# Moving the waits at the seam between the two FFN products, and loading the last residual tiles into four slots

### Which function is being tuned?

```python
h = rms_norm(x, g_pre_ffn[l]) * (1.0 + scale_f) + shift_f
gu = h @ w_ffn_in[l]
g_part, u_part = gu[..., :D_FF], gu[..., D_FF:]
y = (jax.nn.silu(g_part) * u_part) @ w_ffn_out[l]
x = x + gate_f * rms_norm(y, g_post_ffn[l])
```

### Which lines change?

1. SyncE stores the last group of weight sums (w2s) before it waits for the last Winograd weights and issues the first ten loads of the down product; before, it did so behind them.
2. ScalarE waits for all weight sums (w2_sum) ahead of the last Winograd tile's evacuation; before, ahead of the splitting of down step 2. The first three ring slots are rotated, so that step 0 is split into the place of w2t, step 1 into that of raw0 and step 2 into that of wraw.
3. The residual buffer x1r has four tiles in place of eight. Tiles 4 to 7 are loaded into the same places as tiles 0 to 3, each behind the store of the tile that used the place; before, they were loaded at the start of the seventh down product. The two semaphores count even and odd tiles in place of the first and last four.
4. In the plain tiles, the first SiLU comes ahead of the high part of the next weight unit on ScalarE, and the first multiply ahead of that unit's remainder on VectorE.

```diff
-    dn_at = [R0 + 88 * KB, W0, W0 + 16 * KB] + [R0 + 8 * n * KB for n in range(RING - 3)]
+    dn_at = [W0 + 16 * KB, R0 + 88 * KB, W0] + [R0 + 8 * n * KB for n in range(RING - 3)]
...
-    x1r = at("x1r", R0 + 40 * KB, [P, NTOK, D])
+    x1r = at("x1r", R0 + 40 * KB, [P, 4, D])
...
             store_ff(FT - 3, 1, 4 + 2 * (FT - 2))
+            store_w2(KF - 1)
             sp.wait_ge(fs_lo, NPR * NW)
             for m, what in order_of_loads[:10]:
                 load_down(m, what, order_of_loads)
             store_ff(FT - 2, 0, 4 + 2 * (FT - 1))
-            store_w2(KF - 1)
             store_ff(FT - 1, 1, 4 + 2 * FT)
...
                     for t in range(4):
-                        sp.dma_start(x1r[:, t], x1_dram[t]).then_inc(x1r_in[0], 16)
-                if m == 6 * KF and what == "A22":
-                    sp.wait_ge(dn_lo, 2 * 5 * KF)
-                    for t in range(4, NTOK):
-                        sp.dma_start(x1r[:, t], x1_dram[t]).then_inc(x1r_in[1], 16)
-            for t in range(NTOK):
+                        sp.dma_start(x1r[:, t], x1_dram[t]).then_inc(x1r_in[t % 2], 16)
+            for t in range(4):
+                store_tile(t)
+                sp.dma_start(x1r[:, t], x1_dram[t + 4]).then_inc(x1r_in[t % 2], 16)
+            for t in range(4, NTOK):
                 store_tile(t)
...
+            silu_plain(0, 0)
             unit_hi(0)
-            silu_plain(0, 0)
             silu_plain(0, 1)
...
-                if m == 2:
-                    act.wait_ge(w2_sum, 4 * KF)
...
             act.wait_ge(fs_lo, NPR * NW)
+            act.wait_ge(w2_sum, 4 * KF)
             act_pair(NW // 2 - 1, 1, False, {1: 0, 3: 1, 4: 2})
...
+            mult_plain(0, 0)
             unit_lo(0)
-            mult_plain(0, 0)
...
-                dve.wait_ge(x1r_in[t // 4], 64)
+                dve.wait_ge(x1r_in[t % 2], 32 if t < 4 else 64)
...
-                                                   in1=x1r[:, t, hb * NT:(hb + 1) * NT], op0=ALU.mult, op1=ALU.add)\
+                                                   in1=x1r[:, t % 4, hb * NT:(hb + 1) * NT], op0=ALU.mult, op1=ALU.add)\
```

### What did one profiled run look like?

The page is one execution under the profiler, slowest core; times in us unless marked ns, Lnnn a source line. Parts: engine busy times, 40 slices in busy tenths (PEclk is TensorE's granted clock), DMA queues, the critical chain, the costliest instruction groups (busy, mean ns, idle before and its releaser), DMA issues. The chain is left out here.

```text
span 1475.4 us, 19818 instructions
## 1 busy us (share of the span) xinstructions
PE 1408.2 (95%) x6915; PEld 1153.4 (78%) x6923; DVE 982.1 (67%) x1427; ACT 550.8 (37%) x1119; POOL 585.8 (40%) x475
## 2 busy tenths in 40 slices
PE   4899999899999999999999999999999999999998
PEld 2898777777777888888877788888888887788886
DVE  4676777555563656676755686667776664788768
ACT  3721367555454000011333443333333332564543
POOL 0315834333336445334302217777777775000000
PEclk9899999999999999999999999999999999999999
DMA  9400021111302744444222233444444445875763
GB/s 349 138 15 15 23 79 37 58 36 51 114 23 72 196 118 143 112 115 130 86 100 100 86 114 115 133 130 128 133 137 131 132 143 176 296 248 192 252 234 114
DMA packets 174635, 184.63 MB, mean 125 GB/s; under 512 B 15872, under 2 KB 128600, under 8 KB 174048
## 3 DMA queue, kind: packets, MB, share of 16 engines
q1 hardware_dynamic: 168336, 178.87, 38.2%
q10 hardware_dynamic: 6224, 4.77, 1.0%
HBM read 147.94 MB, written 35.68 MB: 124 GB/s over the span
## 5 line engine op out<-in xcount | busy, mean ns | idle before, releaser
L891 POOL TENSOR_TENSOR ws_lo<-s_tmp,ws_hi 128x512 fp32r<-128x512 f32 x76 | 116.4, 1531 | 88.2 <-ACT ws_hi L1167 88.2
L1457 DVE TENSOR_TENSOR pt_lo<-PS,pt_hi 128x512 fp32r<-128x512 f32 (+3 forms) x128 | 74.5, 582 | 97.5 <-ACT pt_hi L1024 97.1
L1893 PE MATMUL PS<-db_hi,da_hi 128*128 128x512 f32 x308 | 120.7, 392 | 5.3 <-DVE sl L1750 5.3
L1893 PE MATMUL PS<-T_hi,ws_hi 128*128 128x512 f32 x320 | 124.5, 389 | 0.0
L1893 PE MATMUL PS<-T_lo,ws_hi 128*128 128x512 f32 x320 | 124.5, 389 | 0.0
L1893 PE MATMUL PS<-T_hi,ws_lo 128*128 128x512 f32 x320 | 124.5, 389 | 0.0
L1893 PE MATMUL PS<-db_lo,da_hi 128*128 128x512 f32 x308 | 120.5, 391 | 0.0
L1893 PE MATMUL PS<-db_hi,da_lo 128*128 128x512 f32 x308 | 120.3, 391 | 0.0
L1893 PE MATMUL PS<-act_hi,w_hi 128*128 128x512 f32 x288 | 113.1, 393 | 0.8 <-DVE w_lo L1695 0.8
L803 POOL CAST w_hi<-wraw 128x1024 fp32r<-128x1024 f32 x39 | 42.6, 1093 | 175.1 <-PE PS L1893 112.3
L1893 PE MATMUL PS<-act_hi,w_lo 128*128 128x512 f32 x288 | 112.1, 389 | 0.0
(11 more groups left out here) (312 smaller groups left out, 3716.8 us busy)
## 6 DMA issues: line engine op xcount, KB each, us to landing
dn_raw<-ff_dram SPq DMA_DIRECT2D x66, 256.0 KB, 4.1
adaraw<-in_w_ada_dram SPq DMA_DIRECT2D x32, 512.0 KB, 4.0
wraw<-in_w_in_dram SPq DMA_DIRECT2D x25, 512.0 KB
wraw<-in_w_ffn_in_dram SPq DMA_DIRECT2D x24, 512.0 KB, 4.9
ff_dram<-sl SPq DMA_DIRECT2D x22, 512.0 KB, 5.9
w2t<-in_w_ffn_out_dram SPq DMA_DIRECT2D x22, 512.0 KB, 6.4
w2sum_dram<-w2s SPq DMA_DIRECT2D x11, 1024.0 KB, 5.8
dn_raw<-w2sum_dram SPq DMA_DIRECT2D x44, 256.0 KB, 4.7
```

The source lines that it names most:

```text
L891: pool.tensor_tensor(ws_hl[i][1][:, :, :], left(par, i), ws_hl[i][0][:, :, :].bitcast(F32), ALU.subtract)\
L1457: nc.vector.tensor_tensor(pt_hl[gp % 3][1][:, 0:n], PS[:, 4 + gp % 2, 0:n], pt_hl[gp % 3][0][:, 0:n].bitcast(F32), ALU.subtract).then_inc( ...
L1893: ins = nc.tensor.matmul(out_ap, lhs[a], rhs[b], start=first and i == 0, stop=last and i == 2)
```

### How long did it take before?

| what | value |
|---|---|
| time, median of 3 | 1477.03 us |
| profiled execution, its own time | 1477.19 us |
| its span | 1475.4 us |
| TensorE matmul busy | 1408.2 us (95%) |
| VectorE busy | 982.1 us (67%) |
| ScalarE busy | 550.8 us (37%) |
| GpSimd busy | 585.8 us (40%) |
| granted TensorE clock, mean | 0.991 |
| multiply of the first plain gate (L1706), at 848.56 us | 0.68 us |
| last matmul of the Winograd scheme begins | 1251.21 us |
| last matmul of the whole kernel begins | 1467.88 us |

### What happened to the run time?

Change in run time: +0.66%.

The changed kernel takes 1486.14 us (median of 4, 1484.16 to 1488.24), against 1476.93 us before: 9.2 us more by the medians, and by the ratio 1.0066 with a 95% interval of 1.0055 to 1.0079, so 8 to 12 us slower. The profiled execution took 1486.08 us, its span is 1484.4 us against 1475.4 us. Over all 31 executions recorded of the changed kernel the median is 1486.83 us.

The account below looks back on a forecast made before the run. The prediction took TensorE to bound the kernel. Its terms, 7 (seam) + 0.5 (slow matmuls) + 0.6 (plain tiles) + 1.5 (tail) = 9.6 us, were taken as 9 us, giving 1486.0 us, range 1481.0 to 1490.0.

Parts of the forecast that it names:

- The seam's length: Between the two FFN products: kept loads issued only after GpSimd's sums make TensorE start near 1264, about 7 us more.
- three pieces: At the seam: sums done near 1253, load landing about 1260.5, then about 3.5 us to TensorE's start.
- the way to no loss: At seam and tail: transfers land in 3.7 us, sums end near 1250.5, time stays near 1477.5 us; same 0.05.
- The shorter last piece: At the seam, after the load: 5.6 us shrink to about 3.5, as VectorE's two remainders no longer run beside GpSimd.
- ScalarE's wait: At the seam: ScalarE copies the last Winograd tile only after the weight sums; no size of its own given.
- The clock behind the pause: After the seam: perhaps 0.5 us more of slow matmuls behind a longer TensorE pause.
- The plain tiles: In the plain tiles: a 0.7 us multiply now precedes the remainder TensorE waits for; 0.6 us more.
- The tail: In the tail: the even tiles' semaphore makes tile 4 wait for the load of tile 6; about 1.5 us.
- the landing: In the tail: the load of tile 6, issued near 1456.2, takes 5.5 to 6.4 us and lands near 1462.
- The sum: Whole kernel: 7 + 0.5 + 0.6 + 1.5 = 9.6 us more, taken as 9 us.

### Why was the prediction right, and where its terms were off?

The forecast was 9 us slower, 1486.0 us; measured were 1486.14 us against 1476.93 us, a ratio of 1.0066.

**The main cause.** SyncE issues the DMAs concerned here in program order. The change puts the store of the last weight sums, with its wait for GpSimd, ahead of the loads that the second FFN product begins with. The sums end 11 us after the first load used to be issued. With this reordering alone the kernel took 1485.57 us against 1476.11 us, and TensorE stood 12.3 us at the seam between the two FFN products in place of 5.3 us. With the seam as before and the rest of the change kept, it took 1479.27 us against 1476.11 us, with a pause of 5.3 us. This is the larger part of the loss.

The Trainium skill, "DMA: Bandwidth & Descriptors", section "Anatomy of one DMA — SWDGE (gpsimd) path", says that DMA engines don't wait on semaphores: the issuing sequencer waits, before dispatch. By that a wait in front of a store holds back the loads behind it. The trace agrees: 11.3 us from one issue (1240.47) to the next, the waiting store at 1251.80, and the load right behind it at 1252.46.

**The seam's length: right.** The prediction built it of three pieces. GpSimd's sums, which ended at 1254.8 before, would end a little sooner, near 1253, as the load of w2t has the queues to itself. They ended at 1251.8 in an execution whose last Winograd matmul began 2.4 us ahead of that of before, so near 1254 on the time axis of before: sooner by 0.7 us, not 1.8 us. So the way to no loss that the prediction named, sums near 1250.5 through less crowded transfers, did not come about. The first load would land six to seven microseconds after its issue; it took 5.5 us (issued at 1252.46, split into high part and remainder by ScalarE from 1258.00). From the split to TensorE's start would pass 3.5 us in place of 5.6 us; it took 3.56 us (1258.00 to 1261.56). Small errors of both signs gave the 7 us forecast and the 7.0 us measured.

The shorter last piece rests on VectorE's two remainders, 1.65 and 1.74 us before, when they ran beside GpSimd's subtractions, and 0.69 us each after, when GpSimd was done. The rows before and then after:

```profile
1252.08 1.65 DVE L1728 TENSOR_TENSOR da_lo<-a_keep,da_hi 128x512 fp32r<-128x512 f32 x1 [16.93 <-ACT da_hi L1238]
1253.65 1.74 DVE L1731 TENSOR_TENSOR db_lo<-b_keep,db_hi 128x512 fp32r<-128x512 f32 x1
```

```profile
1258.73 0.69 DVE L1726 TENSOR_TENSOR da_lo<-a_keep,da_hi 128x512 fp32r<-128x512 f32 x1 [25.95 <-ACT da_hi L1235]
1259.34 0.69 DVE L1729 TENSOR_TENSOR db_lo<-b_keep,db_hi 128x512 fp32r<-128x512 f32 x1
```

The Trainium skill, "GPSIMD Engine Reference", section "8. Key points", says that GpSimd shares its SBUF interfaces with VectorE and that they contend on VectorE instructions with two SBUF inputs. These are such instructions, and the traces agree: 1.0 us saved on each.

**ScalarE's wait: rightly left without a price of its own.** ScalarE now waits for the sums before it copies the last Winograd results. Moved alone, this wait costs 2.4 us of pause, and the kernel took 1478.37 us against 1476.11 us. In the changed kernel ScalarE's two copies behind it are done 4.8 us before the load that ScalarE needs next has landed.

**The clock behind the pause: borne out in two of three traces, size open.** Forecast were 0.5 us of slow matmuls behind a longer pause. Between the traces before and after it was 1.2 us: 14 matmuls at spacings of about 0.43 us behind the pause of 12.3 us, 8 behind that of 5.3 us. The changed kernel with a count for each residual slot had 14 as well. But the kernel with SyncE's order alone had the same pause and only about 6, as many as the two kernels with the seam as before had behind their 5.2 and 5.3 us. The Trainium skill, "TensorE: Matmul & The Clock Gate", section "Part 1: The HAM clock gate (the "warmup" mystery)", names the two levels of 1.2 and 2.4 GHz and says that the number of slow matmuls varies from run to run in one kernel. The traces agree: spacings of 0.43 and 0.23 us, and 6 to 14 slow matmuls at one place. So this term has no single size. In the timed executions it may be larger than in the traces: SyncE's order alone cost 9.5 us by the medians, 2.5 us more than its pause grew by, at a mean granted clock of 0.988 to 0.990 against 0.991 to 0.994. That these 2.5 us are slow matmuls is not shown.

**The plain tiles: true in some traces, not in general.** The forecast said 0.6 us, as a multiply of 0.7 us now stands ahead of the remainder that TensorE waits for; the changed kernel waited 1.40 us there against 0.79 us, and 1.41 us with a count for each residual slot. But in four of seven traces TensorE didn't wait there at all, two of them with the new order. In these four the granted clock had been 0.50 to 0.53 just ahead of it (835 to 840 us), and TensorE ran fewer matmuls in that stretch and so came later; in the three with a wait it had been 1.00. What is hidden behind such a slow stretch costs nothing there. The window of the kernel before, and then of the changed kernel with its seam as before:

```profile
835.00:840.00 5.00, 4.24 (x22) 3.45 (x23) 3.99 (x6) 2.26 (x4) 5.00 (x5) 1.00 0.34 100
```

```profile
835.00:840.00 5.00, 4.90 (x16) 3.73 (x15) 3.79 (x5) 2.18 (x3) 4.76 (x4) 0.50 0.38 112
```

**The tail: the mechanism right, the size half.** The forecast was 1.5 us, because a count over the even tiles makes the residual addition of tile 4 wait for the load of tile 6. It was 3.1 us in the trace of the changed kernel and 2.5 us with the seam undone. The mis-sized term is the landing: 5.5 to 6.4 us was assumed, 7.66 us it took, with stores and loads together in the queues. That the shared count is the cause is shown: with a count for each slot the wait is gone, at about the same landing times (median 7.3 us against 7.6 us), and with the seam restored besides, the kernel is as fast as before within the noise, 1476.32 us against 1475.20 us (ratio 1.0004, interval 0.9995 to 1.0014).

**The sum.** 9.6 us were forecast from the terms, rounded to 9; the terms of the profiled execution add to 11.9 us, of which 2.9 us are hidden by an earlier arrival in parts that the change doesn't touch. The total agreed better than the terms did, and that is luck: an execution that starts the changed part at the same time would have lost 11.9 us by these terms. Over the seven traces that part began between 241.4 us (the changed kernel) and 244.2 us (the kernel before), the two ends of the spread. The timed runs do not add up term by term either: the reordering alone cost as much as the whole change (ratio 1.0066 both times), though the trace of the whole change has 3.1 us more of waiting in the tail. Why the start, where TensorE's granted clock from 30 to 64 us was 0.85 in the trace of the kernel before and 0.90 in the six others, differs so between executions is not settled.

### What carries over to other kernels?

In a queue that one engine issues in program order, a store that waits for a slow producer belongs behind the loads that the bottleneck engine needs next; look up in the trace when its wait would end, and compare that with when the loads behind it are issued today. A semaphore that counts two loads makes the first consumer wait for the second load: with slots refilled late, give each slot its own count, which here took the wait from 3.1 us to none. A moved wait costs only what it ends later than the other inputs of the same step: 2.4 us alone, nothing beside a load for which the same engine then still stood 4.8 us.

### What was not expected of the hardware?

The time of one and the same kernel goes with its granted clock: over 31 executions of the changed kernel, the six with a mean granted clock of 0.991 took 1484.85 us on average, the 13 with 0.988 took 1487.82 us. At one place of the program, behind pauses of 12.3 to 12.4 us, TensorE ran about 6 or 14 matmuls at the lower of its two levels. A change worth under a microsecond can't be read from one trace of such a kernel, and here even a wait that the change lengthens, 0.79 to 1.40 us, is absent where the clock had dipped just before.
